# Dilated attention: the band mask of each head's first pair of far groups as a minimum by VectorE instead of identity matmuls

**Trace summary.** One profiled execution on the slowest core, in us unless ns is written; L12 is line 12 of the kernel. 1 busy time (PEld: TensorE's weight loads), 2 busy tenths in 40 slices (PEclk: granted clock), 3 DMA queues, 4 the chain that ended last, 5 costly groups with the idle time before them and its releaser, 6 DMA issues.

```text
span 3234.8 us, 52968 instructions; the slowest of 8 cores (3212.2 to 3234.8 us)
## 1 busy us (share of the span) xinstructions
PE 3094.6 (96%) x18692; PEld 1603.1 (50%) x18692; DVE 1856.3 (57%) x2480; ACT 1416.9 (44%) x1922; POOL 790.7 (24%) x552
## 2 busy tenths in 40 slices
PE   4989899999999999999999999999999999999998
PEld 2454774444444445486444444444648544444443
DVE  3423465677775543356567877563335666777732
ACT  4353563344443326465344444332637433544511
POOL 2232220023441022331013333102332101333300
PEclk9999999999999999999999999999999999999999
DMA  9747464342645883447233331686444634242142
GB/s 209 147 95 144 101 123 119 93 103 41 118 83 125 202 219 80 92 117 154 84 106 84 66 65 27 163 218 166 100 108 103 144 88 106 61 91 36 25 129 104
DMA packets 239678, 359.20 MB, mean 111 GB/s; under 512 B 165168, under 2 KB 177968, under 8 KB 233392
## 3 DMA queue, kind: packets, MB, share of 16 engines
q1 hardware_dynamic: 211248, 228.13, 26.2%
q0 software_dynamic: 26768, 121.39, 21.7%
q10 hardware_dynamic: 1408, 6.30, 0.6%
HBM read 383.36 MB, written 75.83 MB: 142 GB/s over the span
## 4 chain that ended last, share of the span: by engine, by line
PE 81%; DMA 9%; DVE 4%; issue 2%; ACT 2%; SPq 1%; POOL 1%; ACTq 0%; DVEq 0%; POOLq 0%
PE ps L807 27%; PE ps L648 10%; PE ps L777 10%; PE ps L845 8%; PE ps L770 5%; PE ps L753 5%; PE ps L677 4%; PE ps L707 4%; PE ps L679 4%; DMA x_next<-x 2%; PE ps L609 2%; DMA stat<-sums 1%; DMA v_rows<-v_rows_b 1%; DMA w_v_b<-w_qkv 1%; DMA y<-x 1%
## 5 line engine op out<-in xcount | busy, mean ns | idle before, releaser
L807 PE MATMUL ps<-hT,w_up 128*128 128x512 bf16 x4224 | 918.0, 380 | 12.0 <-DVE t_val L1374 8.2
L807 PEld LDWEIGHTS ps<-hT,w_up 128*128 128x128 bf16 x4224 | 413.2, 98 | 511.4 <-issue 18.7
L1374 DVE SCALAR_TENSOR_TENSOR t_val<-ps,spt,t_val 128x384 f32<-128x384 f32 (+3 forms) x528 | 359.8, 744 | 174.6 <-ACT t_val L1052 167.6
L950 ACT ACTIVATE exp<-ps 128x1024 bf16<-128x1024 f32 (+7 forms) x432 | 382.3, 888 | 159.0 <-PE ps L679 139.5
L1430 POOL TENSOR_TENSOR gT<-t_gate,t_val 128x1024 bf16<-128x1024 f32 x132 | 308.4, 2352 | 431.6 <-DVE t_gate L1374 398.8
L845 PE MATMUL ps<-w_down,gT 128*128 128x512 bf16 x1824 | 394.3, 379 | 5.7 <-DMA w_down<-w_down 4.7
L1374 DVE SCALAR_TENSOR_TENSOR t_gate<-ps,spt,t_gate 128x384 f32<-128x384 f32 (+3 forms) x528 | 359.6, 744 | 27.3 <-ACT t_gate L1052 20.5
L777 PE MATMUL ps<-hT,w_gate 128*128 128x512 bf16 x1536 | 346.2, 379 | 0.0
L648 PE MATMUL ps<-hT,w_qk 128*128 128x512 bf16 x1536 | 333.2, 379 | 4.5 <-DVE v_rows_b L1196 4.5
L845 PEld LDWEIGHTS ps<-w_down,gT 128*128 128x128 bf16 x1824 | 178.2, 98 | 221.8 <-issue 7.5
L1052 ACT ACTIVATE t_gate<-ps,spt 128x1024 f32<-128x1024 f32 x132 | 158.5, 1205 | 217.4 <-POOL gT L1430 174.4
(11 more groups left out here) (197 smaller groups left out, 3699.7 us busy)
## 6 DMA issues: line engine op xcount, KB each, us to landing
w_up<-w_up POOLq DMA_DIRECT2D x66, 512.0 KB, 5.4
x_merge<-x SPq DMA_DIRECT2D x48, 512.0 KB, 5.1
x<-x_merge SPq DMA_DIRECT2D x48, 512.0 KB, 2.7
x<-x SPq DMA_DIRECT2D x48, 512.0 KB, 3.3
y<-x SPq DMA_DIRECT2D x48, 512.0 KB, 4.4
x_next<-x SPq DMA_DIRECT2D x32, 512.0 KB, 5.0
w_qk<-w_qkv POOLq DMA_DIRECT2D x48, 256.0 KB, 5.7
rden<-rden_rows SPq DMA_DIRECT2D x24, 512.0 KB, 5.2
```

Source lines behind the costliest of these rows:

```text
L807: i = pe.matmul(bank(4 * half + tcn), lhsT=wup[u % 3][:, half * 1024 + k * 128:half * 1024 + k * 128 + 128], rhs=hT[:, k * S + tcn * 512:k ...
L950: act.activation(out=tap(expb[p % NEXP], 1024, 0, [(512, 2), (1, cols)]), in_=bankap(b, 0, [(512, 2), (1, cols)]), func=AF.Exp, scale=0.12 ...
L1374: return dve.scalar_tensor_tensor(out=t[:, lo:hi], in0=bank(b, src, hi - lo), scalar=w, in1=t[:, lo:hi], op0=ALU.mult, op1=ALU.add)
```

**Timings so far.**

| what | value |
| --- | --- |
| time, median of 3 runs | 3243.11 us (3239.39 to 3246.2) |
| the profiled execution's own time | 3236.59 us |
| span of its slowest core (the page) | 3234.8 us |
| TensorE busy | 3094.6 us, 96% |
| VectorE busy | 1856.3 us, 57% |
| ScalarE busy | 1416.9 us, 44% |
| chain that ended last | TensorE 81%, DMA 9%, VectorE 4% |
| L679, products with the band table | 1152 on the core, 220.0 us busy |
| L707, TensorE waiting for copies out of its banks (L1234, L1261) | 11.0 us in all |

**Reference program.**

```python
DILATED_PATTERNS = ((128, 1), (512, 4), (2048, 16))   # (window, dilation)

for window, dil in DILATED_PATTERNS:
    half = window // (2 * dil)                        # 64 in all three
    ...
    valid = ((jnp.abs(kj[:, None, :] - qi[:, :, None]) <= half)
             & (kj[:, None, :] >= 0) & (kj[:, None, :] < L))
    s = jnp.where(valid[None, :, None], s, NEG_INF)
    m = jnp.max(s, axis=-1, keepdims=True)
    p = jnp.exp(s - m)
    den = jnp.sum(p, axis=-1, keepdims=True)
    o = jnp.einsum("nbhqk,nbkhd->nbqhd", (p / den).astype(v.dtype), vw)
...
w = jax.nn.softmax(jnp.stack(lses), axis=0)           # the patterns are mixed by their denominators
out = jnp.einsum("pbsh,pbshd->bshd", w, jnp.stack(outs).astype(jnp.float32))
```

**Patch.** The two far groups that lead each head are no longer masked in the scores: their eight products with the identity are gone, and the exponential is taken of the bare scores. In its place VectorE takes, in place, the minimum of the pair's 128 x 1024 bf16 exponentials with a bf16 table that holds 3.0e38 inside the band and 0 outside, repeated over the eight blocks. TensorE's value product of the pair waits for that. The two far groups in the middle of a head keep their products. The operation for a head is put into VectorE's program between the copies of banks 1 and 2 of the head before it; the one for head 0 stands ahead of the copies. The table takes the place of the f16 identity, which is used at the start only.

```diff
+    farb = identh.bitcast(BF16)
...
 def pe_scores(pe, s, mixer, n):
...
-            pe.matmul(bank(b, col, nq), lhsT=keys[:, block * 128:(block + 1) * 128], rhs=tap(qt[hp][e], S, *queries), start=True, stop=False, skip_group_check=True)
+            mm = pe.matmul(bank(b, col, nq), lhsT=keys[:, block * 128:(block + 1) * 128], rhs=tap(qt[hp][e], S, *queries), start=True, stop=mixer == 1 and i < 2, skip_group_check=True)
             add = tap(band, 640, m0, mdims) if mixer else tap(tabs[h % 4], NTB, m0, mdims)
-            mm = pe.matmul(bank(b, col, nq), lhsT=identb[:], rhs=add, start=False, stop=True, skip_group_check=True)
+            if mixer == 0 or i >= 2:
+                mm = pe.matmul(bank(b, col, nq), lhsT=identb[:], rhs=add, start=False, stop=True, skip_group_check=True)
...
 def pe_weighted(pe, s, mixer, n, touched):
...
-        if n % 2 == 0:
+        if mixer and i == 0:
+            pe.wait_ge(s_far, s * 8 + h + 1)
+        elif n % 2 == 0:
             pe.wait_ge(*freed(("sc", s, mixer, n)))
...
+    def dve_far(dve, s, h):
+
+        n = h * NG[1]
+        ex = expb[group_index(s, 1, n) // 2 % NEXP]
+        if s == h == 0:
+            dve.wait_ge(s_cstb, 64)
+        dve.wait_ge(*freed(("sc", s, 1, n)))
+        dve.tensor_tensor(out=tap(ex, 1024, 0, [(128, 8), (1, 128)]), in0=tap(ex, 1024, 0, [(128, 8), (1, 128)]), in1=tap(farb, 128, 0, [(0, 8), (1, 128)]),
+                          op=ALU.min).then_inc(s_far, 1)
...
 def dve_mixer(dve, s, mixer):
...
+        if mixer:
+            dve_far(dve, s, 0)
         for h in range(8):
             if mixer and h and h % 2 == 0:
                 dve_att_a(dve, s, h // 2 - 1)
             for b in range(4):
+                if mixer and b == 2 and h < 7:
+                    dve_far(dve, s, h + 1)
                 (dve_copy_a if mixer else dve_copy)(dve, s, h, b)
...
 def pool_first_rows(pool):
...
+        pool.wait_ge(*full(("ln", 0, 0, 15)))
+        pool.dma_start(out=farb[:], in_=consts_d.ap()[:, C_FAR:C_FAR + 128]).then_inc(s_cstb, 16)
...
+    consts[:, C_FAR:C_FAR + 128] = np.where(np.abs(np.arange(128)[:, None] - np.arange(128)[None, :]) <= 64, 3.0e38, 0.0)
```

More of the change, by code:

```diff
@@ L76 @@
 NTB = B_OK.shape[1]
-C_ID, C_BAND, C_COS, C_SIN, C_SW, NCC = 0, 128, 768, 2816, 4864, 4992
+C_ID, C_BAND, C_COS, C_SIN, C_SW, C_FAR, NCC = 0, 128, 768, 2816, 4864, 4992, 5120
 SP_GPRE, SP_GPOST, SP_FPRE, SP_FPOST, SP_BADA, SP_CW0, SP_CW1, SP_CW2, SP_CB, SP_C = 0, 8, 16, 24, 32, 80, 124, 168, 212, 256
@@ L453, in build @@
     s_ln, s_rdena, s_recip = sem("log_den_a"), sem("rden_a_right_ready"), sem("rden_a_left_ready")
+    s_far = sem("far_masked")
     s_drow, s_rrow, s_rst, s_rden = sem("den_row_gathered"), sem("den_row_inverted"), sem("rden_row_stored"), [sem("rden_spread%d" % e) for e in range(2)]
```

**Effect.** The kernel now needs 0.59% more time.

The changed kernel takes 3261.95 us (median of 4 runs, 3260.21 to 3266.39) against 3242.29 us (median of 4, 3239.39 to 3246.2): 1.0059 of the time before, 95% interval 1.0046 to 1.0073, or 19.7 us more.

What follows compares the result with a forecast made beforehand. The prediction took TensorE to bound the dilated stage, with VectorE lacking idle time in places. It added 19 us of TensorE standing, took off 10.7 us of removed products, wrote +8.5 us, and forecast 3252 us, range 3242 to 3267 us.

Steps and rivals of the forecast that it cites:

- The main cause: VectorE's chain after each odd head: no pause from 1418.99 to 1435.49, two minimums added, so TensorE waits for the second.
- The stand at odd heads: At heads 3, 5 and 7 of three sequences TensorE stands about 2.1 us each, 19 us in all.
- The estimate of 0.7 us for the minimum: T, the length of each of 24 added VectorE minimums: put at 0.7 us, between 0.6 and 1.23.
- little lost at the other heads: Without reciprocals ahead, copies of banks 0 and 1 take 2.8 us and the minimum ends about when TensorE arrives.
- the saving: On TensorE, eight identity products per head removed: 0.45 us a head, 10.7 us for twenty-four heads on a core.
- The sum: Whole kernel: 19 us of standing less 10.7 us saved, written as +8.5 us; about +18 us with T at 1.23.
- The strongest way to the other side: Unseen slack in VectorE's chain, TensorE hardly stands, 3235 us; chance of faster by over 0.2%: 0.08.

**Why the prediction had the direction right and the size too small.**

- **The main cause.** It was said that VectorE, idle 43% of the time, works without a pause around the reciprocals after each odd head, and that two minimums in this chain make TensorE stand at heads 3, 5 and 7. That is what happened. The time rose from 3242.3 to 3262.0 us (ratio 1.0059, 1.0046 to 1.0073), and a pair of heads went from 25.0 to 27.2 us. With the eight products per head put back beside the minimum a pair still took 27.3 us and the kernel 3256 to 3259 us: the removed work had been in time that TensorE stands anyway. With GpSimd out of the way, halving the reciprocals brought an odd head from 14.25 to 12.6 us and the kernel from 1.0051 to 0.9997 of the time before, with every minimum still in place.
- **The stand at odd heads.** 2.1 us was forecast, and the head distances give 2.0 us: 14.28 us, against 12.26 us for a head that VectorE does not hold. The estimate of 0.7 us for the minimum fits there, 0.67 us measured. The rest of this agreement is partly luck. TensorE was taken to arrive 0.9 us earlier than before and would have come 0.5 us earlier, and the hand-over from the minimum to TensorE was put at 0.1 us and is 0.25 us (1450.22 to 1450.47). The Trainium skill, VectorE: DVE Perf Modes, in the section "The perf-mode tier table (the rule you actually need)", has a two-input operation run at twice the speed when its data are bf16; the trace agrees roughly, 0.67 to 0.69 us against 1.23 us for the f32 multiply of the same 1024 columns.
- **The first step that failed: little lost at the other heads.** It was said that at heads 2, 4 and 6 the minimum ends about when TensorE arrives. That took 0.7 us for a minimum that took 1.4 us there, and TensorE stood 0.7 us, 9 x 0.7 = 6 us in all. The 1.4 us come from GpSimd: its copy of the near keys starts with VectorE's first copy (1431.65 and 1431.69), since both wait for the same value product, and the minimum does not get through until the copy ends at 1435.39. With that copy halved and the next one behind the minimum, the same minimums took 0.69 us and the even head 12.26 us instead of 12.95 us. The Trainium skill, SBUF — State Buffer, in the section "Who interferes with whom", states that a VectorE instruction with two SBUF inputs contends with a GpSimd instruction that reads SBUF, that the contention is an exclusive lock, and that the order of issue decides who blocks; the trace agrees, as the minimum, issued second, ends 0.55 us after the copy.
- **The second step that failed: the saving.** It was put at 0.45 us a head, 10.7 us in all, the length of the removed products. The scores of the leading pair did become 0.45 us shorter, but a head that VectorE does not hold went only from 12.50 to 12.26 us, both with no mask at all and with GpSimd kept away from the minimum. That is 24 x 0.24 = 6 us. The forecast left out that TensorE needs ScalarE to free the banks of the scores: with no mask, the next scores began at 1445.41, after the exponential that read their banks until 1445.16, and 0.2 us later than the pace of the kernel before. The trace shows this wait; no run changed ScalarE's work. With the mask left out and nothing in its place the whole kernel took 0.9989 of the time before (0.9976 to 1.0001).
- **The sum.** The forecast added 19 us of standing and took off 10.7 us, written as +8.5 us (8.3 us by these rounded terms). With the measured sizes it is 18 + 6 - 6 = +18 us, near the measured +19.7 us. So the forecast was short by about 6 us at the even heads and about 5 us in the saving.
- **The strongest way to the other side**, that hidden slack in the chain takes the new work up, did not come: the chain ran from 1431.69 to 1450.22 with no gap above 0.1 us.

**What to carry to other kernels.**

An engine that is 57% busy can have one stretch without slack, and the price of an added operation is read there: follow the engine from the event that starts the stretch to the one that another engine waits for, and add each insertion that lies between. Then look at what GpSimd does at the same moment, because a VectorE operation with two SBUF inputs may have to wait for its instruction to end. Where such a chain holds the bottleneck engine, work taken off that engine is worth almost nothing until the chain is shortened. Even where it does not, the work taken off counts in full only if the next thing is ready: here a head gained 0.24 us from 0.45 us of removed products, as ScalarE had not yet freed the banks. No kernel was run with the minimum at another place of VectorE's program, so whether a better place exists stays open.

**What the runs showed of the hardware.**

- A minimum of 128x1024 bf16 with both inputs in SBUF takes 0.67 to 0.69 us alone. Begun during a GpSimd instruction that reads SBUF, it ends 0.54 to 0.55 us after that instruction and shows all of the wait as its own duration: 1.40 us at 1434.54, when GpSimd's copy ran until 1435.39, and 2.03 us at 1440.83, when GpSimd's multiply ran until 1442.32. With the products put back it was issued later, at 1433.08 with the copy running until 1433.60, and took 1.06 us. A busy row can hide a wait.
- It goes the other way too: GpSimd's copy of the middle keys, begun under a minimum, took 4.26 us, and 3.80 us when the minimum had ended before.
- TensorE went on 0.25 us after the minimum that it waited for had ended (1435.94 to 1436.19, and 1450.22 to 1450.47).
- VectorE's copies from PSUM kept 0.68 to 0.69 us beside the same GpSimd copies.
